# Backward keys of phase 1 through a transposing DMA instead of TensorE, in a hybrid GLA and gMLP block

## The edit

For supertiles q = 2 to 14 the transposes on TensorE and the copy on ScalarE are replaced by a transposing load, issued by the sync engine from the copy of the keys that is stored in DRAM anyway. On TensorE the first product of v moves ahead of the products of u, and `pe_kv(q, 1)` behind the first product of z_gmlp. On VectorE the input evacuation `h_evac` and, behind it, the addition and scaling of the state stand ahead of `vsn`; on ScalarE the state's second copy stands ahead of the SiLUs.

```diff
+        def kb_dma(q):
+            return 2 <= q < NST - 1
+        def load_kb(e, q):
+            e.wait_ge(st_qk, 16 * (q + 1))
+            e.wait_ge(p_kv, n_kv(q - 1))
+            e.dma_start_transpose(out=ktokT, in_=qks[st1(q)[1]][:, KB * D:(KB + 1) * D]).then_inc(ld_kt, 16)
...                                                   # sync engine
                 if j >= 1:
                     pr_store(e, j - 1)
+                if kb_dma(q):
+                    load_kb(e, q)
...                                                   # pe_kv
+            if kb_dma(q):
+                e.wait_ge(ld_kt, 16 * (q - 1))
             for h4 in range(4):
-                ins = e.matmul(P[c][:, h4 * 256:(h4 + 1) * 256], lhsT=ktok[:, k, h4 * 128:(h4 + 1) * 128],
+                m = 2 * h4 + k if kb_dma(q) else 4 * k + h4
+                ins = e.matmul(P[c][:, h4 * 256:(h4 + 1) * 256], lhsT=ktokT[:, m, :],
...                                                   # TensorE, loop of phase 1
                 tm(X, Wvs, hq, 0).then_inc(p_vs, 1)
-                if q < NST:
+                if q == NST - 1:
                     e.wait_ge(d_sp, 2 * j)
                     pe_kt(e, q, c)
...
                 tm(X, Wvs, hq, 1).then_inc(p_vs, 1)
-                if q < NST:
-                    e.wait_ge(a_kt, q + 1)
+                if q == NST - 1:
+                    e.wait_ge(a_kt, 3)
                     pe_kv(e, q, 1)
+                if 3 < s < NST:
+                    e.wait_ge(d_sp, 2 * j)
+                    tm(c, Wv, h, 0).then_inc(p_v, 1)
...
                 fm(a, Wu, hq, 512).then_inc(p_u, 1)
-                if 3 < s < NST:
-                    e.wait_ge(d_T, n_state(q, 0) + 1)
-                    tm(c, Wv, h, 0).then_inc(p_v, 1)
                 e.wait_ge(a_vs, 2 * j + 2)
                 fm(X, Wzm, hq, 0).then_inc(p_zm, 1)
+                if kb_dma(q):
+                    if s > 3:
+                        e.wait_ge(a_v, 2 * s + 1)
+                    else:
+                        e.wait_ge(d_sp, 2 * j)
+                    pe_kv(e, q, 1)
...
                 if q < NST and has_kv(q, 1):
-                    if s == 3:
-                        e.wait_ge(d_T, n_state(q, 0) + 1)
-                    else:
-                        e.wait_ge(a_v, 2 * s + 1)
+                    e.wait_ge(d_T, n_state(q, 0) + 1)
                     pe_kv(e, q, 0)
...                                                   # ScalarE, loop of phase 1
-                if 0 < j and q < NST:
+                if q == NST - 1:
                     act_kt(e, q)
...
                 gelu_u(j, 0)
-                if q < NST:
+                if q == NST - 1:
                     act_state(e, q, 1)
                 gelu_u(j, 1)
...
                     exps(s)
+                if kb_dma(q):
+                    act_state(e, q, 1)
                 for n in range(2):
                     silu_zm(j, n)
...                                                   # VectorE, loop of phase 1
-                if q < NST:
+                if q == NST - 1:
                     add_T(q, 0)
                     e.wait_ge(d_T, n_state(q, 0) + 1)
                     scale_T(q, 1)
...
                     decay(s, 1)
+                if s + 1 < NST:
+                    h_evac(s + 1, Y)
+                if kb_dma(q):
+                    add_T(q, 0)
+                    e.wait_ge(d_T, n_state(q, 0) + 1)
+                    scale_T(q, 1)
                 e.wait_ge(p_sg, 2 * j)
                 for k in range(2):
                     e.wait_ge(a_lr, j + 1)
                     e.tensor_scalar(out=vsn[:, k, :], ...)
-                if s + 1 < NST:
-                    h_evac(s + 1, Y)
```

More of the change, by code:

```diff
@@ L978, in pe_phase2 @@
                     e.wait_ge(ld_v, 16 * (s + 1))
-                    e.wait_ge(ld_kt, 16 * s)
+                    e.wait_ge(ld_kt, 16 * (NST - 3 + s))
                     e.wait_ge(v_bm, 2 * j + 2)
@@ L1063, in act_kt @@
         def act_kt(e, q):
-            e.wait_ge(p_kt, q + 1)
+            e.wait_ge(p_kt, min(q + 1, 3))
             if q >= 1:
@@ L1371, in act_phase2 @@
                             e.wait_ge(st_qk, 16 * NST)
-                            e.wait_ge(p_kt, NST)
+                            e.wait_ge(p_kt, 3)
                         e.activation(out=tl[n][:], in_=P[(d, a)[n]][:, :], func=AF.Tanh, scale=0.5).then_inc(b_ml, 1)
@@ L1564, in k_mults @@
                 if q >= 1:
-                    e.wait_ge(p_kt, q)
+                    e.wait_ge(p_kt, min(q, 2))
                 mults(q, ((KB, 1, C[1][:, :, 0:64], d_kb),), pr)
```

## The program it belongs to

```python
h = rmsnorm(x, norm_g) * (1 + scale) + shift
p = h @ w_in                       # q k v z_gla ra_f ra_b u vs z_gmlp m_gla m_gmlp
log_a_b = max(log_sigmoid(ra_b @ alpha_bw_w + alpha_bw_b) / 16, -1.25)
# backward direction, chunks of 64 tokens, 4 heads
k_end = k * exp(b_last - b)                       # the backward keys
chunk_kv = einsum('bhnsd,bhnsv->bhndv', k_end, v) # needs the keys with tokens on the partitions
state = decay * state + chunk_kv
...
u = gelu(u); vs = layernorm(gelu(vs))
y_gmlp = (u * (ws @ vs + bs) * silu(z_gmlp)) @ w_br_gmlp
merged = sigmoid(m_gla) * y_gla + sigmoid(m_gmlp) * y_gmlp
out = rmsnorm(x + gate * (merged @ w_out), final_g)
```

## The kernel as it stood

| | us |
|---|---|
| time before, median of 3 (1515.73 to 1533.65) | 1525.04 |
| profiled execution, its own time | 1513.83 |
| its span, slowest core (all: 1500.0 to 1512.3) | 1512.3 |
| TensorE busy | 1425.6 (94%) |
| VectorE busy | 934.6 (62%) |
| ScalarE busy | 828.4 (55%) |
| chain that ended last: TensorE / DMA / VectorE / ScalarE | 86% / 4% / 4% / 2% |
| transposing loads of phase 2, issue to landing, median of 15 | 6.5 |
| store of q and k to DRAM, issue to landing, median | 4.2 |

### One profiled run, no edit

How to read it: one execution, slowest core, us unless ns; L and a number is a source line. 1 busy time by engine, 2 the same in 40 slices (tenths; PEclk the granted TensorE clock), 3 DMA queues, 4 the chain that set the end, 5 groups by cost and what they waited for, 6 DMA issues and landing times.

```text
span 1512.3 us, 29850 instructions; the slowest of 8 cores (1500.0 to 1512.3 us)
## 1 busy us (share of the span) xinstructions
PE 1425.6 (94%) x11324; PEld 1057.9 (70%) x11324; DVE 934.6 (62%) x1352; ACT 828.4 (55%) x1246; POOL 35.6 (2%) x71
## 2 busy tenths in 40 slices
PE   3767989999999999999899999999999999999997
PEld 0444867777777767776677777877778777787775
DVE  1555788888888878877534464445554446444554
ACT  1443777777777877764434544355444454435542
POOL 2100000000000000000000000000000000000000
PEclk9787999999999999999999999999999999999999
DMA  9997455566555523346562443324433244332411
GB/s 284 189 204 182 96 149 162 160 168 175 168 168 156 151 106 112 120 154 202 196 211 79 136 147 114 107 77 138 147 117 120 78 140 147 108 109 77 140 56 57
DMA packets 76405, 212.07 MB, mean 140 GB/s; under 512 B 23328, under 2 KB 23584, under 8 KB 70376
## 3 DMA queue, kind: packets, MB, share of 16 engines
q1 hardware_dynamic: 65000, 189.16, 36.3%
q0 software_dynamic: 11264, 21.01, 10.3%
HBM read 158.52 MB, written 79.18 MB: 157 GB/s over the span
## 4 chain that ended last, share of the span: by engine, by line
PE 86%; DMA 4%; DVE 4%; issue 2%; ACT 2%; SPq 1%; another core or an unknown queue 1%; POOL 0%; DVEq 0%; ACTq 0%; POOLq 0%
PE ps L898 29%; PE ps L626 20%; PE ps L891 14%; PE ps L619 14%; DMA W<-w_in 2%; DMA W<-w_ada 1%; PE ps L914 1%; DVE T L1696 1%; PE ps L1035 1%; PE ps L907 1%; PE ps L611 1%; PE ps L655 1%; PE ps L633 1%; PE ps L648 1%; DMA tmm<-s_hts 1%
## 5 line engine op out<-in xcount | busy, mean ns | idle before, releaser
L898 PE MATMUL ps<-hT,W 128*128 128x256 bf16 x2048 | 228.9, 273 | 3.4 <-ACT BB L1286 3.2
L626 PE MATMUL ps<-hT,W 128*128 128x256 bf16 x1920 | 218.9, 274 | 5.3 <-DVE hT L1518 2.0
L898 PEld LDWEIGHTS ps<-hT,W 128*128 128x128 bf16 x2048 | 198.5, 98 | 31.5 <-issue 9.0
L626 PEld LDWEIGHTS ps<-hT,W 128*128 128x128 bf16 x1920 | 188.1, 98 | 31.9 <-issue 5.9
L1789 DVE SCALAR_TENSOR_TENSOR qk<-qk,ps 128x1024 f32<-128x1024 f32 x32 | 39.1, 1221 | 247.5 <-PE ps L898 247.5
L619 PE MATMUL ps<-W,hT 128*128 128x512 bf16 x608 | 141.5, 388 | 13.0 <-DMA W<-w_in 8.9
L619 PEld LDWEIGHTS ps<-W,hT 128*128 128x128 bf16 x608 | 59.4, 99 | 82.7 <-issue 21.7
L891 PE MATMUL ps<-W,hT 128*128 128x512 bf16 x512 | 115.7, 379 | 0.0
L898 PE MATMUL ps<-Cf,W 128*128 128x256 bf16 x1024 | 114.4, 273 | 0.0
L891 PE MATMUL ps<-W,vb 128*128 128x512 bf16 x480 | 108.5, 379 | 0.0
L898 PEld LDWEIGHTS ps<-Cf,W 128*128 128x128 bf16 x1024 | 100.2, 98 | 11.6
(11 more groups left out here) (222 smaller groups left out, 2473.5 us busy)
## 6 DMA issues: line engine op xcount, KB each, us to landing
xt<-x SPq DMA_DIRECT2D x32, 512.0 KB, 5.0
xt<-s_qk SPq DMA_DIRECT2D x16, 1024.0 KB, 5.0
s_qk<-qk SPq DMA_DIRECT2D x15, 1024.0 KB, 4.2
W<-s_wst SPq DMA_DIRECT2D x6, 2048.0 KB, 9.9
W<-w_ada SPq DMA_DIRECT2D x8, 1024.0 KB, 13.7
s_pr<-prodT SPq DMA_DIRECT2D x16, 512.0 KB, 3.5
hT<-s_hts SPq DMA_DIRECT2D x16, 512.0 KB, 4.2
vb<-s_v SPq DMA_DIRECT2D x16, 512.0 KB, 5.9
```

The source lines that it names most:

```text
L626: ins = e.matmul(P[pr][:, m * ST:(m + 1) * ST], lhsT=W[:, kc, c0 + m * 128:c0 + (m + 1) * 128], rhs=h[:, kc, :], start=(kc == 0), stop=(kc ...
L898: ins = e.matmul(P[pr][:, m * ST:(m + 1) * ST], lhsT=W[:, kc, c0 + m * 128:c0 + (m + 1) * 128], rhs=h[:, kc, :], start=(kc == 0), stop=(kc ...
```

## On the chip

The kernel now needs 1.2% more time.

The changed kernel takes 1537.76 us (median of 4 runs, 1533.09 to 1541.15) against 1521.51 us for the kernel before on the same chip (1515.73 to 1533.65): ratio 1.0118, 95% interval 1.0087 to 1.015. It is slower, by 1.2%.

A forecast was written before the change was run, and what follows sets the result against it. TensorE was taken to set the pace where the change acts; little of the 7.9 us saved would arrive, and 0.9 us of waiting plus 0.3 us a step made 13 us over eleven supertiles. Forecast 1538 us, range 1521 to 1554.

The forecast's parts named there:

- removing the eight transposes: TensorE, phase 1: thirteen sets of 0.61 us leave, 7.9 us at most, little arriving because TensorE waits there instead.
- the SiLU would end some 1.4 us later: ScalarE, phase 1: second GELU of u and state copy delay the SiLU; after 0.5 us slack, 0.9 us new waiting.
- VectorE's later work: VectorE, phase 1: its work to the next decay products starts later, for perhaps 0.3 us more a step.
- 1.2 us in eleven supertiles, 13 us: Phase 1: 1.2 us loss each over the eleven supertiles that have the whole ScalarE chain, 13 us in all.
- the load, with some 15 us before its first use, is hidden: Transposing load of the keys, phase 1: some 15 us before first use, so it should be hidden.
- The other side: Phase 1: ScalarE and VectorE keep up, all transposes count, 1517 us; no own chance, faster by over 1% given 0.10.

The follow-up runs named there:

- the two ScalarE edits: Changed kernel with v product behind both u products again and state's second copy cut to 32 columns for supertiles 2 to 14: step 40.1 us, ratio 1.005.

## Review

### Why the prediction was right, and where it was not

The main cause: the SiLU of an ordinary supertile starts 1.39 us later in the step (31.86 us in, against 30.47), because the change puts the state's copy (0.96 us) right before it on ScalarE, and the second GELU of u behind a later product of TensorE (0.43 us). TensorE's spatial product waits for that SiLU. It had 0.32 us of usable slack, so the step grows by 1.07 us, ten times in phase 1: 10.4 of the 18.1 us that phase 1 grew by from supertile 3 to 15 (medians over the cores). With the copy cut to 32 of 1024 columns the step went from 40.9 to 40.1 us; with that, the old order of the v and u products and the old order on VectorE it went to 39.8, the step of before.

Point by point:

- That removing the eight transposes, 7.9 us in all at most, would bring next to nothing: right. The 1.3 us between the two products of vs (411.19 to 412.50 us in the kernel before) pass anyway, since the second goes into the PSUM pair that the first's GELU is still reading. The second starts 5.81 us into the step with the transposes and without. Two runs show it: with the transposes and the copy put back in the new order the step stayed 40.9, and with the state's copy cut short and the old orders of the v product and of the normalized vs, but no transposes in it, the step came to 39.8 and no lower.
- That the SiLU would end some 1.4 us later, of which 0.5 us is slack: right in the mechanism, 1.39 us, but the slack was sized too large. The first SiLU ended 0.46 us before the spatial product, of which 0.14 is the handover that stays, so 0.32 us could be used and the growth was 1.07 us, where 0.9 was said.
- That VectorE's later work would add perhaps 0.3 us to the decay products: wrong. TensorE does wait 0.40 us for the low-rank input now, but inside the time in which it would wait for the GELU, so it adds nothing.
- That this comes to 1.2 us in eleven supertiles, 13 us: 1.04 us in ten, 10.4 us. The eleventh is the gate step, which has a cause of its own.
- That the load, with some 15 us before its first use, is hidden: right for twelve of thirteen, though with less room, mostly 9.8 us (8.4 to 15.3), in which it lands in 4.4 to 9.0. For supertile 2 it is wrong: the load took 9.1 us on core 7 and TensorE, with no product of v ahead of the state product, wanted it after 5.9; it waited 3.35 us (0.7 to 4.3 over the cores), with slower input transposes behind it. The first step grew by 3.1 us, and with the transposes in place of the loads it was 38.0 and not 41.7 us long. The step of the argument that failed is the one that took every supertile for the one whose rows I had.
- The gate product was not in the prediction at all. It shares its PSUM pair with the state product that was moved ahead of it, and waits 2.96 us for an addition that was moved back on VectorE; at the clock of 1.2 GHz granted after the wait (0.50) it takes 4.95 us for 3.60. The step grew by 4.6 us. This cause is read from the trace; no run put that order back by itself, and the step stayed at 48.1 to 48.6 us in all of them.
- The other side, all transposes count and ScalarE and VectorE keep up, 1517 us: refuted by the steps of 40.9 us with the transposes put back and 39.8 us with the lateness undone.

So the mechanism of the ordinary step was right, and the time lies where it was forecast partly by compensation: 2.6 us too much in the ordinary steps, 7.7 us of two single steps left out, and a kernel before that itself measured 1521.51 and not the 1525.04 us from which the forecast was counted. The time is also that of the slowest core, which in the profiled run took 506.8 us for the stretch in which the median core took 498.9. That 1538 us was said and 1537.76 measured is luck.

VectorE's order is a second limit hidden under the first. With the normalized vs put back ahead of the input evacuation, and nothing else, nothing was gained (step 41.0, within 0.1 of the changed kernel). Behind the two ScalarE edits it was worth 0.3 us: 40.1 to 39.8.

The ratio of the run with the transposes put back lies lower than its steps account for (1.0066 against 1.0118, 7.9 us, of which the steps show 4.1). What the rest is stays open; the intervals of the two touch.

### What to carry to other kernels

Work taken from the engine that is nearly always busy counts only if what follows it was ready. Look at what released the next instruction behind it, here a GELU that ended 0.14 us before the next product began; the end of that wait, not the busy share, sets the time. Before a pass is moved on an engine with much idle time, follow what stands behind it to the next semaphore that the bounding engine waits on, and compare the delay with the slack there, less the handover: 0.32 us of usable slack stood against 1.39 us of delay in this case. Check the odd iterations by themselves (the first, and the one with extra work in a shared buffer), as two steps of twelve made 7.7 of 18.1 us.

### What the runs showed of the hardware

A wait of 2.96 us on TensorE was followed by a granted clock of 0.50 for some 3 us (558.5 to 561.5 on core 7 of the changed kernel); the waits of about 1 us in the ordinary steps of that core left it at 1.00 (205 to 555 us). So the long wait cost 1.35 us more than itself. In the kernel before a wait of 2.04 us (to 195.67) was already followed by 0.51 (196.5 to 200), with 32 products taking 5.32 us for 3.66.

Thirteen transposing loads of 128 x 1024 bf16 values raised the DMA packets under 512 B from 23328 to 37056, 1056 for each load, and the loads took 1.2 to 1.6 us of issue time each on their queue (core 3), against 0.3 us for the plain store of the keys. They landed in 4.4 to 9.0 us, the first in up to 10.5. Neither was felt by TensorE in the ordinary steps: 40.9 us with them and without.
